# A hybrid decoder block: where the rotation table is built, and when the first expert weights are loaded

## The diff under test

The table is widened from 64 to 256 columns tile by tile: ScalarE multiplies the other component by the sine of the step (`turn_products`), VectorE multiplies by the cosine and adds (`double_turn`), and GpSimd does none of it. State tile j is done at piece 4 + j for all j; before, tiles 0 to 7 stood one piece later and tiles 8 and 9 together at piece 13. The loads of pair 1, and two rows of pair 0's second-layer weights, are issued one by one as buffers come free, partly into buffers of the front. The expert bias sum moves from pair 0 into the combination of pair 1, where both products are summed in PSUM.

```diff
-SSM_AT = {p: [p - 5] for p in range(5, 13)} | {13: [8, 9]} | {4 + j: [j] for j in range(10, NST)}
+SSM_AT = {4 + j: [j] for j in range(NST)}
...
+        def w2_row(i, m, x, j, odd):
+            if is_first(i) and (m, x, j // 2) == (0, 0, 0):
+                return (y_sb, mats[:, 1024:2048])[j]
+            return w2_piece(i, m, x, j // 2, odd)[:, j % 2, :]
...
             b1_load(sp)
+            sp.dma_start(w2_row(0, 0, 0, 1, 0).unsqueeze(1), w2_rows(0, 0)[:, 1:2, :]).then_inc(w2_row_in, 16)
+            sp.wait_ge(x1_sq, 2)
+            sp.wait_ge(x1_ss, 2)
+            sp.dma_start(w2_row(0, 0, 0, 0, 0).unsqueeze(1), w2_rows(0, 0)[:, 0:1, :]).then_inc(w2_in[0], 16)
             sp.wait_ge(logit_ps, 2)
             w2_load_half(sp, 0, 0, 1, w2_piece(0, 0, 0, 1, 0))
...
-            sp.wait_ge(w1_used, 1)
-            for x in range(2):
-                w2_load_half(sp, x, 0, 0, w2_piece(0, 0, x, 0, 0))
-            sp.wait_ge(w1_used, 2)
-            w2_load_half(sp, 1, 0, 1, w2_piece(0, 0, 1, 1, 0))
+            for half in range(2):
+                sp.wait_ge(w1_used, 1 + half)
+                w2_load_half(sp, 1, 0, half, w2_piece(0, 0, 1, half, 0))
+            w1_load_pair(sp, 2, 2, 0, 1)
             for half in range(2):
                 sp.wait_ge(w1_used, 3 + half)
                 w2_load_half(sp, 0, 1, half, w2_piece(0, 1, 0, half, 0))
-            with sp.Fori(1, NB - 1, 2) as i:
-                load_block(i, (2 * i, 2 * i + 1), 1, 0)
-                load_block(i + 1, (2 * i + 2, 2 * i + 3), 0, 1)
+            for k in range(2):
+                sp.wait_ge(w1_used, 5 + k)
+                for x in range(2):
+                    w1_load(sp, 1, 2 + x, k, x, 1, w1_in[0] if k else w1_part_in)
+            sp.wait_ge(w1_used, 8)
+            for x in range(2):
+                w1_load_pair(sp, 2 + x, 1, x, 1)
+            sp.wait_ge(w2_used, 1)
+            w1_load_pair(sp, 3, 2, 1, 1)
+            sp.wait_ge(w2_used, 2)
+            for x in range(2):
+                w1_load_pair(sp, 2 + x, 3, x, 1)
+            load_w2(1, (2, 3), 1)
+            with sp.Fori(2, NB - 2, 2) as i:
+                load_block(i, (2 * i, 2 * i + 1), 0, 1)
+                load_block(i + 1, (2 * i + 2, 2 * i + 3), 1, 0)
+            load_block(NB - 2, (E - 4, E - 3), 0, 1)
             load_block(NB - 1, (E - 2, E - 1), 1, 0, True)
...
-            pool.wait_ge(turn_base, 1)
-            for j0, j1 in ((4, 8), (8, NST)):
-                js = slice(j0, j1)
-                for n, pr, pi in ((64, "t1", "t2"), (128, "th", "thk")):
...
+            def turn_products(j, n):
+                if n == 64:
+                    if j >= 4:
+                        act.wait_ge(turn_full, j - 3)
+                    step_sin, done = sm["t2"], turn_a
+                else:
+                    act.wait_ge(turn_half, j + 1)
+                    step_sin, done = sm["thk"], turn_b
+                for r in range(2):
+                    ins = nc.scalar.activation(turn_p[r][:, j % 4, 0:n], turn[:, j, 1 - r, 0:n], ACT.Identity,
+                                               scale=step_sin[:, j:j + 1])
+                ins.then_inc(done, 1)
+            def turn_group(j):
+                if j < NST:
+                    turn_products(j, 128)
+                if j + 2 < NST:
+                    turn_products(j + 2, 64)
...
-            for n in (1, 2, 4, 8, 16, 32, 64, 128):
-                tiles = NST if n < 64 else 4
+            tiles = NST
+            for n in (1, 2, 4, 8, 16, 32):
...
+            def double_turn(j, n):
+                if n == 64:
+                    dve.wait_ge(turn_a, j + 1)
+                else:
+                    dve.wait_ge(turn_b, j + 1)
+                step_cos, done = (sm["t1"], turn_half) if n == 64 else (sm["th"], turn_full)
+                for r, op in ((0, ALU.subtract), (1, ALU.add)):
+                    ins = V.scalar_tensor_tensor(turn[:, j, r, n:2 * n], turn[:, j, r, 0:n], step_cos[:, j:j + 1],
+                                                 turn_p[r][:, j % 4, 0:n], ALU.mult, op)
+                ins.then_inc(done, 1)
             def state_tile(j):
                 if j == 0:
                     dve.wait_ge(cT_ready, 2)
-                if j == 4:
-                    dve.wait_ge(turns_ready, 1)
-                if j == 8:
-                    dve.wait_ge(turns_ready, 2)
+                    double_turn(0, 64)
+                    double_turn(1, 64)
+                if j + 2 < NST:
+                    double_turn(j + 2, 64)
+                double_turn(j, 128)
+                dve.wait_ge(turn_full, j + 1)
...
             ranks(1)
+            first_bias(0, hid_banks, slot_halves)
             first_gather(1)
...
-                first_bias(i, odd, hid, halves)
+                if later:
+                    first_bias(i, hid, halves)
+                if not later:
+                    for kk in range(W1P // 2):
+                        pe.wait_ge(w1_in[kk], 64)
...
-                        ins = T.matmul(ps, gateT[:, tokens], b2_sb[:, cols], start=True, stop=True)
-                    else:
-                        ins = T.matmul(ps, put[:, tokens], y_sb[:, cols], start=True, stop=True)
+                        T.matmul(ps, gateT[:, tokens], b2_sb[:, cols], start=True, stop=False)
+                    ins = T.matmul(ps, put[:, tokens], y_sb[:, cols], start=not bias, stop=True)
```

More of the change, by code:

```diff
@@ L141, in hybrid_block @@
         turn_t = sgf[:, 0:4096].rearrange("p (a j n) -> p a j n", a=2, j=NST)
+        turn_p = [sgf[:, at:at + 512].rearrange("p (b n) -> p b n", b=4) for at in (2560, 3584)]
         lam_prod = qs[:, 0:128].rearrange("p (i n) -> p i n", i=2)
@@ L152, in hybrid_block @@
         b2_sb = tmp[0:E, 0:2, :, :].rearrange("p a b n -> p (a b n)")
-        b1_all, b1_pick, fold = mats[:, 0:N], mats[:, N:N + 2 * SLOT], mats[:, 1024:1024 + E]
+        b1_all, b1_pick, fold = mats[:, 0:N], mats[:, N:N + 2 * SLOT], mats[:, 640:640 + E]
         big = tmp[0:1, :, :, :].rearrange("p a b n -> p (a b n)").rearrange("p (a b) -> p a b", a=MAX_EXTRA)
@@ L169, in hybrid_block @@
         b1_in = sem("b1_in")
+        w2_row_in = sem("w2_row_in")
         fold_ready = sem("fold_ready")
@@ L175, in hybrid_block @@
         pool_step = sem("pool_step")
-        turns_ready = sem("turns_ready")
+        turn_a = sem("turn_a")
+        turn_b = sem("turn_b")
+        turn_half = sem("turn_half")
+        turn_full = sem("turn_full")
         coef_ready = sem("coef_ready")
@@ L281, in hybrid_block @@
         bu_bank, yo_bank = bank[2], bank[3]
-        rank_bank, count_bank = bank01[:, 0, 0:2 * E], pair[:, 1, 0:E]
+        rank_bank, count_bank = (bank01[:, 0, 0:E], pair[:, 0, 0:E]), pair[:, 1, 0:E]
         def col(a, n=1):
@@ L508, in _ @@
             sp.wait_ge(last_c0, 1)
-            sp.wait_ge(added, (extra + NB) * 2 + 1)
+            sp.wait_ge(added, (extra + NB) * 2 - 1)
             sp.dma_start(out[0, :, 0:N].rearrange("(t p) n -> p t n", p=P), x_acc[:, :, 0:N]).then_inc(out_in, 16)
@@ L514, in _ @@
                 else:
-                    sp.wait_ge(added, (extra + NB) * 2 + 2)
+                    sp.wait_ge(added, (extra + NB) * 2)
                 sp.dma_start(out[0, P * tt:P * tt + P, N:2 * N], x_acc[:, tt, N:2 * N]).then_inc(out_in, 16)
@@ L565, in _ @@
             nc.gpsimd.tensor_tensor(cT[:, 1, :, :], w[2], w[0], ALU.subtract).then_inc(cT_ready, 1)
-            pool.wait_ge(turn_base, 1)
-            for j0, j1 in ((4, 8), (8, NST)):
-                js = slice(j0, j1)
-                for n, pr, pi in ((64, "t1", "t2"), (128, "th", "thk")):
[L571 to L581, removed]
-                    else:
-                        nc.gpsimd.tensor_tensor(turn[:, js, 1, n:2 * n], a, b, ALU.add).then_inc(turns_ready, 1)
-            pool.wait_ge(y_read, 4)
+            pool.wait_ge(sout_ready, 1)
             step(nc.gpsimd.tensor_tensor(fold, ident[:, 0:E], ident[:, E:2 * E], ALU.add))
@@ L630, in copy_t @@
                     nc.scalar.activation(dst, ps, ACT.Identity, scale=gain).then_inc(t_read, 1)
-            for c in range(7):
+            def turn_products(j, n):
[15 more added lines that the diff above has]
+                    turn_products(j + 2, 64)
+            for c in range(7):
+                if c == 2:
+                    act.wait_ge(turn_base, 1)
+                    for j in range(2):
+                        turn_products(j, 64)
+                    for j in range(3):
+                        turn_group(j)
                 act.wait_ge(piece_used, 2 * c + 2)
@@ L657, in _ @@
                                pcol[:, gain:gain + 1])
+                    for j in (2 * c - 1, 2 * c):
+                        turn_group(j)
                 else:
@@ L660, in _ @@
                         nc.scalar.copy(v_tok[:, tt, N * (c // 6):N * (c // 6) + N], ps[:, tt, :]).then_inc(chunk_read, 1)
+                    if c == 6:
+                        turn_group(11)
```

(96 more changed lines are left out.)

## The computation

```python
def reference(x, ...):
    h = rms_norm(x, norm1_gain)
    u_ssm, q, k, v, g_ssm, g_attn = split(h @ w_in)      # x is 256 x 1024, w_in 1024 x 5632
    y = s5_ssm(u_ssm, ...)                               # 32 groups x 64 complex states, scan over 256 tokens
    z = gelu(y)
    ssm_out = z * sigmoid(z @ w_glu + b_glu)
    attn_out = diff_attention(q, k, v, ...)              # 8 heads, causal, two softmaxes per head
    x = x + (sigmoid(g_ssm) * (ssm_out @ w_proj_ssm) + sigmoid(g_attn) * (attn_out @ w_proj_attn)) @ w_out
    h2 = rms_norm(x, norm2_gain)
    return x + moe_ffn(h2, ...)                          # top 4 of 32 experts, all float32

def expert(xb, w1, b1, w2, b2):                          # w1 1024 x 2048, w2 1024 x 1024
    h = xb @ w1 + b1
    gate, up = min(h[..., ::2], 7), clip(h[..., 1::2], -7, 7)
    return ((up + 1) * gate * sigmoid(1.702 * gate)) @ w2 + b2
```

## Where the time went without the edit

| | before |
|---|---|
| time, median of 3 (lowest to highest) | 1261.17 us (1259.69 to 1262.69) |
| the profiled execution: time, span | 1264.75 us, 1262.6 us |
| mean granted TensorE clock | 0.977 |
| TensorE busy | 1157.9 us (92%) |
| VectorE, ScalarE, GpSimd busy | 398.4, 142.5, 59.6 us |
| moved by DMA | 440.99 MB, mean 349 GB/s |
| chain that ended last | TensorE 58%, DMA 31%, VectorE 7%, ScalarE 1% |

### Its profile

How to read it: one execution, slowest core, us unless ns; L and a number is a source line. 1 busy time by engine, 2 the same in 40 slices (tenths; PEclk the granted TensorE clock), 3 DMA queues, 4 the chain that set the end, 5 groups by cost and what they waited for, 6 DMA issues and landing times.

```text
span 1262.6 us, 13126 instructions
## 1 busy us (share of the span) xinstructions
PE 1157.9 (92%) x5115; PEld 486.1 (38%) x5115; DVE 398.4 (32%) x936; ACT 142.5 (11%) x325; POOL 59.6 (5%) x65
## 2 busy tenths in 40 slices
PE   7979999999999999898898989898989898898997
PEld 4434444544543433334242424242433324242432
DVE  6997867511333302212030303030211203030302
ACT  2101123511110100000000001010100000000101
POOL 5560000000000000000000000000000000000000
PEclk9989989999999999999999999999999999999999
DMA  9423222685589999999999999999999999999996
GB/s 306 153 67 105 97 69 96 237 336 196 201 346 383 426 428 427 429 429 429 429 428 429 428 429 429 428 429 428 429 429 428 429 428 429 428 429 428 428 423 245
DMA packets 50447, 440.99 MB, mean 349 GB/s; under 512 B 5093, under 2 KB 5298, under 8 KB 23794
## 3 DMA queue, kind: packets, MB, share of 16 engines
q1 hardware_dynamic: 49066, 439.77, 84.4%
q0 software_dynamic: 592, 0.67, 0.3%
q10 hardware_dynamic: 760, 0.15, 0.1%
HBM read 439.54 MB, written 1.05 MB: 349 GB/s over the span
## 4 chain that ended last, share of the span: by engine, by line
PE 58%; DMA 31%; DVE 7%; ACT 1%; issue 1%; SPq 1%; DVEq 0%; ACTq 0%
DMA ring<-in_w_exp 31%; PE pair L1702 16%; PE bank L1664 12%; PE bank L1359 9%; PE t_bank L1612 2%; PE y_bank L1612 2%; PE pair L1631 2%; PE pair L1359 2%; PE bank L1395 1%; PE bank L1408 1%; PE bank L1681 1%; PE pair L1758 1%; PE bank L1546 1%; PE pair L1546 1%; PE bank L1724 1%; PE t_bank L1631 1%
## 5 line engine op out<-in xcount | busy, mean ns | idle before, releaser
L1664 PE MATMUL bank<-ring,zT 128*64 128x512 f32 x1904 | 440.0, 614 | 69.9 <-DMA ring<-in_w_exp 69.7
L1664 PEld LDWEIGHTS bank<-ring,zT 128*64 128x64 f32 x1904 | 142.7, 141 | 365.5 <-issue 306.0
L1192 DVE TENSOR_SCALAR uu<-bank 128x512 f32<-128x512 f32 x30 | 20.8, 692 | 628.3 <-PE bank L1664 628.3
L1702 PE MATMUL pair<-ring,sg 128*64 128x512 f32 x952 | 209.3, 594 | 0.0
L1702 PEld LDWEIGHTS pair<-ring,sg 128*64 128x64 f32 x952 | 67.6, 137 | 137.6 <-issue 137.6
L1359 PE MATMUL bank<-ring,hT 128*128 128x512 f32 x256 | 116.3, 609 | 0.0
L744 ACT ACTIVATE sg<-uu 128x512 f32<-128x512 f32 x30 | 19.0, 632 | 501.2 <-DVE uu L1192 501.2
L1359 PEld LDWEIGHTS bank<-ring,hT 128*128 128x128 f32 x256 | 48.9, 195 | 62.4 <-issue 62.4
L1359 PE MATMUL pair<-ring,hT 128*128 128x512 f32 x96 | 42.6, 596 | 0.0
L758 ACT COPY sg<-pair 128x512 f32<-128x512 f32 x30 | 17.6, 587 | 193.2 <-PE pair L1702 193.2
L1612 PEld LDWEIGHTS t_bank<-sg,qs 128*128 128x128 f32 x240 | 29.4, 196 | 12.2 <-issue 12.2
(11 more groups left out here) (345 smaller groups left out, 909.1 us busy)
## 6 DMA issues: line engine op xcount, KB each, us to landing
ring<-in_w_exp SPq DMA_DIRECT2D x174, 2048.0 KB, 26.9
ring<-in_w_exp SPq DMA_DIRECT2D x31, 1024.0 KB, 9.6
ring<-in_w_in SPq DMA_DIRECT2D x22, 1024.0 KB, 5.2
ring<-in_w_proj_attn SPq DMA_DIRECT2D x4, 1024.0 KB, 9.7
ring<-in_w_out SPq DMA_DIRECT2D x4, 1024.0 KB, 5.5
ring<-in_w_proj_ssm SPq DMA_DIRECT2D x2, 1024.0 KB, 9.1
ring<-in_w_exp SPq DMA_DIRECT2D x4, 512.0 KB, 23.0
x_acc<-in_x SPq DMA_DIRECT2D x1, 1024.0 KB, 4.8
```

Of the source, the lines that this page charges most:

```text
L1192: V.tensor_scalar(ga, hid[:, :, :, 0], 7.0, None, ALU.min).then_inc(g_ready, 1)
L1664: ins = T.matmul(hid[n][h, :], xT[:, k, h], w1_piece(i, k, x, odd)[:, N * n:N * n + N], start=False, stop=(k == W1P - 1))
L1702: ins = T.matmul(ps_y[h, c, :], actT[:, f, h], w_, start=(f == 0), stop=(f == KT - 1))
```

## Measured

Faster: a run takes 1.5% less time than it did.

| | before | after |
|---|---|---|
| time, median of 4 runs (lowest to highest) | 1260.99 us (1259.69 to 1262.69) | 1243.29 us (1241.06 to 1245.99) |
| the profiled execution: time, span | 1264.75, 1262.6 us | 1245.99, 1244.2 us |
| mean granted TensorE clock | 0.977 | 0.981 |
| VectorE, ScalarE, GpSimd busy | 398.4, 142.5, 59.6 us | 385.6, 159.8, 23.6 us |

The kernel is faster by 17.7 us by the medians. The ratio of the times is 0.985, with an interval of 0.9831 to 0.987; at 1261 us this is 18.9 us, and 16.4 to 21.3. The profiled execution was the slowest of the four after.

What follows compares the result with a forecast made beforehand. TensorE's gaps were taken to bound the kernel until the experts, the weight stream at 428 to 429 GB/s from about 380 us. Front 14 us and loads 5: 1261 - 14 - 5 = 1242 us, range 1234 to 1252.

Steps and rivals of the forecast that it cites:

- That TensorE sets the pace of the front and the weight stream that of the rest: TensorE's gaps set the pace until the experts, the weight stream from about 380 us; front savings reach the end almost whole.
- The table: At the state inputs: GpSimd's table work and eight wide VectorE operations go, saving 7 us, plus 2 of slow products.
- The schedule: At the first head: one tile at piece 13 in place of two removes most of the delay, about 6 us.
- the extra short operations: In the front: four short operations per tile on either engine, about 1 us per tile each; 1 us taken off.
- The loads: After 347 us: earlier loads, one more MB landed ahead and a shorter first block win back about 5 of 9 us.
- first term: The front before the experts: table and schedule, less 1 us for short operations, give 14 us in all.

## Looking back

### Why the prediction was right, and which of its terms were off

The kernel went from 1261 to 1243.3 us. Its main cause is the new rotation table, which is built tile by tile by ScalarE and VectorE and leaves GpSimd idle: with it alone the kernel was 11.5 us faster, and its first attention projection started 13.7 us earlier. The new places of the state tiles bring 3.5 to 5 us more on top of it (both together 16.4 us) and nothing by themselves (ratio 1.001). The earlier and finer loads bring 5 to 6 us (alone 5.7). About 3 us of this sum are missing in the whole change, which was 18.9 us faster by its ratio of 0.985. They are less than the intervals of the runs together, and two places are known where the profiled execution lost such amounts: 3.3 us ahead of the experts, and 1.7 at the last pair. Whether its other runs lost them too is not known.

- That TensorE sets the pace of the front and the weight stream that of the rest, so that time saved in front reaches the end: right. With the front alone changed, the first attention projection, the first expert product and the last pair all came 17.2 to 17.3 us earlier, and from the first expert product to the last pair passed 881.2 us as before.
- The table was predicted to remove a wait of 7 us near 76 us and 2 us of slow products. Right in mechanism, and a little short in size: gone are 6.9 us of waiting there, 1.3 us of waiting at the transposes before it, which had no term, and 2.7 us of slow products, so 10.9 in place of 9. The ninth and tenth pieces of the input projection start 8.1 and 8.9 us earlier than before, although one more state tile (2 us of TensorE) lies ahead of them, and no wait is left from 50 to 100 us. With the table alone, and the same tiles ahead of it as before, the tenth piece starts 10.6 us earlier. That GpSimd's silence is the larger part of the cause was tested: with useless multiplications put back on GpSimd the change lost 9.8 us again, and VectorE's multiplications of two SBUF inputs took 2.79 us a pair beside GpSimd and 1.29 without. The prediction compared a multiplication of two SBUF inputs (4.51 us) with one that reads PSUM (1.30 us), and the second sort isn't slowed by GpSimd at all. It came to no harm, as the like sort also takes 1.29 us undisturbed. The table also takes wide operations off VectorE ahead of tile 0. They are twelve, eight multiplications and four additions or subtractions, where the prediction counted eight, and eight shorter ones come in their place. What this part is worth by itself no run separates from GpSimd's silence.
- The schedule was predicted to give 6 us at the first head, and the extra short operations to cost 1 us, 14 us for the front in all. This step was mis-sized and wrongly divided. The front, table and places together, gave 16.4 us by the times and 17.3 to 18.0 by the traces. TensorE's wait at the first head fell only from 3.2 to 1.5 us, but all products behind it kept the full clock (0.90 before and 1.00 after, from 150 to 200 us); the large group took 7.08 in place of 9.07 us, and two small ones about 1 in place of 2 us each. In the profiled execution, where the front is 18.0 us shorter, 10.9 of them are the table's share above, and 7.1 are left where 5 were predicted. VectorE's busy time from 100 to 150 us rose from 37.0 to 41.5 us, and one wait of 0.5 us for it at a state tile is new (at 107 us); nothing else shows of the 1 us for the extra operations. And the two gaps are not one for each part: the table alone already brought the wait at the first head to 1.0 us, and the schedule without the table only moved the waiting forward, to 10.8 us near 60 to 80 us.
- The loads were predicted to win back 5 of the 9 us of stream that were short. Right: from the first expert product to the last pair the stream takes 875.7 to 876.3 us in all four kernels with the new loads, and 881.2 to 881.5 in all four without. 2.4 us of this can be laid to the one more MB that is there ahead (1.05 MB at 428 GB/s). The first block's second layer now starts 34.4 us after its first product and no longer 37.9, so its buffers come free 3.5 us earlier, since the bias sums have moved to the second pair, where TensorE spends 8.4 us on combinations while the stream runs on at 421 to 424 GB/s. How the 5.3 us divide between these two is argued from the traces and not tested by a run of its own.
- What the prediction did not have: the first biases of pair 0 (`first_bias`) were moved ahead of the second gather of its tokens, where they must wait for their load. In the profiled execution a wait of 1.8 us took the place of one of 1.1, and the biases and the gather behind it ran at half the clock (2.0 us for the biases in place of 1.1, 4.0 for the gather in place of 2.3), so that the first expert product came only 14.7 us earlier at the end of a front that was 18.0 us shorter. With only this order put back the kernel took 1240.8 us, and the first expert product was 17.3 us earlier. Whether the order costs anything in the median stays open, as the intervals overlap (0.9811 to 0.9862 against 0.9831 to 0.987). Nor did it have the last pair, where sixteen products took 5.35 us at a granted clock of 0.68. In three of the eight kernels that were run, which all do the same work there, they took 5.1 to 5.4 us in the profiled execution, and in five, the kernel before among them, 3.65. So this is no work of the change, but it moves single times by 1.7 us.

So 14 and 5 us stand against 16.4 and 5.7, with some 3 us less in the whole than in the sum; the forecast of 1242 us lies 1.3 us from the median since its short first term and the unforeseen loss have nearly the same size. That part of the agreement is luck.

### What to carry to other kernels

Before work is put on GpSimd because it is idle, look at what VectorE does at the same time: here 33 us of GpSimd's work slowed VectorE's operations with two SBUF inputs by factors of 1.6 to 4, and TensorE, which waited on them, lost about 10 us. A schedule that asks for a result earlier is worth nothing until the producer can deliver it; test the parts of a joint change alone, since here one was worth 11.5 us, the other nothing, and both about 16. In a kernel whose rest is a weight stream, compare marks in the chain (end of the front, first product, last wait for weights), which separate a 5 us effect in single traces that the medians of four runs barely resolve.

### What the runs showed of the hardware that was not expected

- The slowing of VectorE by GpSimd depends on where VectorE reads from and on how many inputs it reads there: beside a busy GpSimd a pair of 128x512 multiplications took 2.79 us (4.50 in the kernel before) with both inputs in SBUF, and 1.28 us with one in PSUM. Two scans over 256 columns took up to 4.50 us in place of 1.27. A reduction of one SBUF input of 1024 columns kept its 1.22 us.
- Here a gap of TensorE often cost more than itself. After the wait of 6.9 us in the kernel before, the same sixteen products took 7.84 us in place of 7.06, and the small groups ahead of them 2.07 and 1.84 us in place of 1.05 and 0.98. A wait of 1.8 us was followed by a granted clock of 0.50 in one kernel (317 to 322 us of the whole change), and waits of 1.2 us at the same place in two others were not. At the last pair, behind waits of 1.3 and 1.0 us that all eight kernels that were run have, the granted clock was 0.68 to 0.71 over the next products in three kernels, and 1.00 in the others.
- The old front varied from execution to execution. With the loads alone the low clock came one piece earlier in the profiled execution (a group of 9.10 us at 151.5 us, behind a wait of 1.0 us after which the kernel before kept the full clock), the wait of 3.2 us at the first head was absent, and the front was 3.8 us shorter. Of that kernel four runs took 1253.5 to 1255.1 us and four 1258.8 to 1259.8; whether this parts them is not shown.
